# Gated-DeltaNet scan on eight cores: the two steps of a pair in adjoining slots instead of one step in every three slots

## The chip, the cores and the metric

One Trainium2 chip, all 8 NeuronCores of it. Each core works on one half of the output tokens of one of four batch entries; nothing is exchanged between cores. The metric is the device time in microseconds (us) of the slowest core, lower is better.

## The reference

One layer of a hybrid backbone. Tokens (256 of context, 4096 latent, 1024 wide) are normalised, modulated and projected; four heads run a bidirectional chunked gated DeltaNet, four heads a bidirectional retention; then an output projection, a SwiGLU and a final norm. The change is in the DeltaNet heads. Of them the reference computes, chunk after chunk:

```python
def step(S, xs):
    u_c, w_c, q_c, qk_c, k_c, gl = xs
    v_new = u_c - einsum('bhck,bhkv->bhcv', w_c, S)
    o = einsum('bhck,bhkv->bhcv', q_c, S) + einsum('bhij,bhjv->bhiv', qk_c, v_new)
    S = gl * S + einsum('bhck,bhcv->bhkv', k_c, v_new)
    return S, o
```

u, w come from a triangular solve inside each chunk. The kernel takes chunks of 128 tokens, 34 of them, once forward and once backward.

## The kernel before, in words

**Stages.** Conditioning and norms; then the four DeltaNet heads (`*_gdn`, from 227 us to some 940 us of the trace); then retention (`*_sums`, `*_outs`); then output projection and feed-forward (`*_ffn`). A core keeps 16 chunks (OWN0 to OWN1, 2 to 18) as its own; forward it scans chunks 0 to 17, backward all 34.

**Groups and steps.** `gdn_groups()` (L155) pairs chunks: a group is two neighbouring chunks of one direction, 26 groups to a head. Each group goes through levels 0 to 9, one level per slot: decay, scores, then seven rounds of inverting a triangular matrix by doubling (TensorE product, ScalarE copy `Xs`, TensorE product, VectorE merge by mask, L137), and last the product `WT`. A step of the scan takes one chunk of each direction that is still running, with the state in `Sf` (f32) and `Sb` (bf16). Steps 0 to 17 of a head carry both directions, steps 18 to 33 only the backward one. Steps 2a and 2a+1 take the two chunks of the same group in each direction. Of steps 2 to 17 the forward chunk is an own one, of steps 18 to 33 the backward chunk: these have an output.

**The plan.** `gdn_plan()` (L182) is an order written out ahead. Time is counted in slots; group N starts at slot 3N, so three slots (a "three", numbered k within the head when group k starts in it) hold one level each of groups k, k-1, k-2 and the tenth level of k-3. `at` maps a slot to its step. Slots of kind 0, 1 and 2 (the slot's place in its three) have fixed programs on every engine: `pe_slot0..2`, `act_slot0..2`, `dve_slot0..2`, `pool_slot0..2`. `every` is 3. For steps below 18 the distance of the odd step to the even one is `lag` = 3, and they stand in kind 1: one step in each three from three 4 on. For the others it is 1: the even step in kind 1, the odd one in kind 2. A head lasts 78 slots, 26 threes; the last steps of a head reach into the first threes of the next.

**What a step issues.** TensorE: `pe_y`, two products a direction into bank 4 (after `Sb` of the step before) and for an own chunk one with `Sb` and `qT`; later in the slot `pe_kv`, one product a direction into bank 5, which waits for `yb` and, where the step before had an output, for VectorE to have added that (`o_dve`); in the next slot `pe_o`, one product, which waits for `Sf` of the step (`Sf_ok`). ScalarE: `act_y` (bank to `yb`), `act_o` (scaled output part). VectorE: `dve_states`, for each direction one instruction that makes `Sb` and one that makes `Sf` (L131), and in the next slot `dve_o`, which adds into `oacc`. GpSimd adds only outputs of the backward direction.

**Orders that matter here.** TensorE in a slot of kind 2: step, level 2 (with key transposes), post of the next head's convolution (a product with `ksq` or transposes of `vF`), output, levels 8 and 5 first parts, convolution of the next head, update (`pe_kv`), level 8, convolution, level 5. In kind 0: levels 0, 3, output, step, level 9, projection of the next head, level 6, update, and on. In kind 1: output, step, level 1, projection, gates, levels 7 and 4, update, and on. The first part of level k reads the merge of level k-2. VectorE in kind 2: `ktg`, output, merge 1, `vtok` (when the next head converts v), states, merges 7 and 4. In kind 0: output, convolution's silu, states, merges 5 and 2. In kind 1: output, scores, states, merges 6 and 3, gate `zs`. Gates of z are in threes 8, 10, 12 and 14 (`ZG`), in kind 1. While a head is scanned, projection and convolution of the next head run in the same slots: k and q in threes 0 to about 14, v from 14 on. In head 3 there is no next head; instead `pe_modulate` has two f32 products in each slot from 8 to 71.

Of the kernel before, what the change touches and what calls it, by code (L numbers as in the profile page):

```python
# [181 lines left out]
def gdn_plan(groups, steps, every=3):  # L182


    NG, NS = len(groups), len(steps)
    at = {}
    t = -1
    for h in range(4):
        for i, st in enumerate(steps):
            lag = 3 if i < 18 else 1  # L190
            t = max([t + 1] + [every * (NG * h + a["n"]) + 10 + (i % 2) * lag for a in st])
            at[t] = (h, i)
    span = every * NG
    plan = []
    for slot in range(t + 3):
        live = []
        for N in range(4 * NG):
            if 0 <= slot - every * N <= 9:
                live.append((N, N // NG, groups[N % NG], slot - every * N))
        h = min(slot // span, 3)  # L200
        plan.append(dict(h=h, rel=slot - span * h, live=live, y=at.get(slot), o=at.get(slot - 1), sq=at.get(slot - 2)))
    return plan


def build():
# [26 lines left out]
    with top:  # L232
# [160 lines left out]

        groups, steps = gdn_groups()
        plan = gdn_plan(groups, steps)
        NG, NST = len(groups), len(steps)

# [1987 lines left out]
```

How the kernel before makes its waits and increments, by code:

```python
    def wait_ge(self, sem, value):  # L75
        if self.real is None or self.had.get(sem.num, 0) >= value:
            return
        self.had[sem.num] = value
        if not self.carries:
            self.real.wait_ge(sem, value)
            return
        if self.ahead:
            self.stand_alone()
        self.ahead = (sem, value)
# [1 line left out]
    def stand_alone(self):  # L86
        if self.alone is None:
            self.alone = self.real.wait_ge(*self.ahead)
        else:
            self.alone.wait_op(self.ahead[0], self.ahead[1], "sem-ge")
            self.alone = None
        self.ahead = None
# [361 lines left out]
        def end_of(e, k):  # L454
            e.drain().then_inc(*stage.up((k, e.real is None)))
            e.wait_ge(stage.sem, 4 * k)
# [2 lines left out]
        def sp_program(sp):  # L460
# [10 lines left out]
            sp.dma_start(abT[:], adabT[:, :]).then_inc(*d_bias.dma())  # L471
            sp.dma_start(gm[:, 0:8], gmixT[:, :]).then_inc(*d_bias.dma())
            sp.dma_start(gm[:, 8:16], gffnT[:, :]).then_inc(*d_bias.dma("bias"))
            for c in range(NCH):
                if c >= 6:
                    sp.wait_ge(*xn.at(c - 6))
                sp.dma_start(xts[c % 6][:], xs[c * 128:(c + 1) * 128, :]).then_inc(*d_xt[c % 6].dma(c))
                if c == 5:
                    sp.dma_start(lmf[:], cst[:, CB_LM * 128:(CB_LM + 14) * 128]).then_inc(*d_lmf.dma("lmf"))
            sp.wait_ge(stage.sem, 4 * 1)
            for q in range(16):
                if q >= 2:
                    sp.wait_ge(*adp.at(q - 2))
                elif q:
```

## Time and profile before

| | us |
|---|---|
| median of 3 runs | 1855.26 (1853.11 to 1988.49) |
| the profiled execution, own time | 1853.26 |
| its span, slowest core (core 0) | 1851.6 |
| its other cores' spans | 1827.7 to 1848.7 |
| start of the first decay of head 0 to that of head 3's last group, core 0 | 227.9 to 933.0 |

The span reaches from the first to the last instruction of the slowest core; the execution's own time has 1.7 us around it. Engines are PE (TensorE), DVE (VectorE), ACT (ScalarE), POOL (GpSimd). Matmul records last longer than the array is held, as they overlap; what a product costs is read from the starts of neighbours. A few matmul records are missing from the trace; there a start-to-start distance holds one more product than is listed.

### The profile page before, as it was taken

The page shows a single profiled execution, that of the slowest core. Times are in us where ns is not written, and L with a number is a line of the kernel's source. Part 1 is how long each engine was busy: PE and PEld are TensorE (multiplying, and loading weights), DVE is VectorE, ACT ScalarE, POOL GpSimd, SP SyncE. Part 2 cuts the span into 40 slices and gives each one's busy share as a digit, 9 for nine tenths or more (in the row PEclk, how much of TensorE's full clock was granted, in tenths as well). Part 3 has the DMA queues.
Part 4 walks back from the last instruction along what each step waited for, and adds up shares of the span by engine and source line. Part 5 has one row for each costly group of instructions (what it writes and reads, how often), then busy time and mean ns, then how long its engine had stood idle before and what let it go on. Part 6 is the DMA issues. An engine that isn't in the chain of part 4 may idle for free. (4 is left out here: it accounts for less than half of the span.)

```text
span 1851.6 us, 35510 instructions; the slowest of 8 cores (1827.7 to 1851.6 us)
## 1 busy us (share of the span) xinstructions
PE 1585.3 (86%) x14022; PEld 1005.4 (54%) x14174; DVE 1012.4 (55%) x2653; ACT 889.7 (48%) x2265; POOL 559.7 (30%) x766
## 2 busy tenths in 40 slices
PE   6448999999998999899948967962788999999998
PEld 1434567667765766556727856851343444444443
DVE  0432367887798879766743684575345232232212
ACT  2743466777677667644561472372333233242211
POOL 0011243354425333322234665663011011021110
PEclk9558999999999999999968997995899999999999
DMA  9750100100100000233313101004899599498591
GB/s 289 215 120 1 18 2 8 13 8 2 19 2 8 2 8 2 85 100 104 104 20 54 24 1 24 1 1 130 184 201 209 128 114 137 114 119 121 92 124 46
DMA packets 156628, 136.66 MB, mean 74 GB/s; under 512 B 22320, under 2 KB 139824, under 8 KB 156464
## 3 DMA queue, kind: packets, MB, share of 16 engines
q0 software_dynamic: 118816, 55.68, 25.1%
q1 hardware_dynamic: 37648, 78.70, 13.3%
q8 instruction: 114, 1.87, 0.4%
q14 instruction: 50, 0.41, 0.1%
HBM read 181.65 MB, written 8.39 MB: 103 GB/s over the span
## 5 line engine op out<-in xcount | busy, mean ns | idle before, releaser
L137 DVE CAST_PREDICATED yT<-lm,bank 128x256 bf16<-128x256 uint8 (+1 forms) x728 | 281.7, 409 | 124.6 <-PE bank L106 120.8
L106 PE MATMUL bank<-yT,wst 128*128 128x512 bf16 x1380 | 311.6, 383 | 14.6 <-DMA wst<-w_fi 11.1
L106 PEld LDWEIGHTS bank<-yT,wst 128*128 128x128 bf16 x1408 | 138.2, 99 | 181.5 <-issue 16.3
L115 ACT CAST Xs<-bank 128x256 bf16<-128x256 f32 x624 | 206.7, 377 | 45.3 <-PE bank L106 42.4
L146 POOL DMA_DIRECT2D wst<-w_fi x88 | 77.9, 891 | 438.2 <-PE bank L106 432.0
L106 PE MATMUL bank<-hT,wqk 128*128 128x512 bf16 (+2 forms) x677 | 188.1, 366 | 3.0 <-ACT Lrow L115 1.2
L121 DVE TENSOR_TENSOR aT<-bank,sg 128x512 bf16<-128x512 f32 x88 | 60.9, 692 | 227.6 <-PE bank L106 192.4
L106 PEld LDWEIGHTS bank<-yT,Xs 128*128 128x128 bf16 x1248 | 103.0, 97 | 134.4 <-ACT Xs L115 86.2
L106 PE MATMUL bank<-yT,Xs 128*128 128x64 bf16 x1248 | 155.1, 195 | 20.0 <-ACT Xs L115 16.9
L106 PE MATMUL bank<-yT,Mn 128*128 128x128 bf16 x1248 | 157.3, 221 | 10.8 <-DVE yT L137 1.7
L112 ACT ACTIVATE sg<-bank 128x512 bf16<-128x512 f32 x88 | 52.5, 597 | 226.5 <-PE bank L106 226.3
L121 POOL TENSOR_TENSOR Ks<-ktg,neG 128x256 bf16<-128x256 bf16 x104 | 63.8, 614 | 313.3 <-DVE ktg L118 308.5
L106 PE MATMUL bank<-wfo,aT 128*128 128x512 bf16 x690 | 151.9, 379 | 0.7
L106 PE MATMUL bank<-rwk,hT 128*128 128x256 bf16 x1088 | 129.0, 279 | 17.7 <-DMA rwk<-w_in 17.7
L106 PE MATMUL bank<-Xs,yT 128*128 128x64 bf16 x1040 | 129.9, 193 | 0.0
L106 PEld LDWEIGHTS bank<-rwk,hT 128*128 128x128 bf16 x1088 | 107.8, 100 | 32.3 <-DMA rwk<-w_in 17.9
L115 ACT CAST yT<-bank 128x256 bf16<-128x256 f32 (+2 forms) x188 | 86.7, 461 | 74.4 <-PE bank L106 68.2
L112 ACT ACTIVATE fsq<-x 128x1024 bf16<-128x1024 f32 x32 | 33.7, 1054 | 172.3 <-DVE x L121 172.3
L106 PEld LDWEIGHTS bank<-yT,Mn 128*128 128x128 bf16 x1248 | 87.4, 98 | 50.5 <-DVE yT L137 32.4
L106 PEld LDWEIGHTS bank<-wfo,aT 128*128 128x128 bf16 x704 | 68.9, 98 | 83.1
L121 DVE TENSOR_TENSOR rts<-bank,cs_sb 128x256 f32<-128x256 f32 x200 | 70.8, 417 | 60.8 <-PE bank L106 54.1
L112 ACT ACT_TABLE_LOAD x74 | 94.9, 1283 | 8.6 <-PE bank L106 6.3
(243 smaller groups left out, 3358.9 us busy)
## 6 DMA issues: line engine op xcount, KB each, us to landing
wst<-w_fi POOLq DMA_DIRECT2D x88, 512.0 KB, 9.9
xt<-xs SPq DMA_DIRECT2D x34, 512.0 KB, 6.9
ob<-w_fo SPq DMA_DIRECT2D x22, 512.0 KB, 8.4
kT<-ada_w SPq DMA_DIRECT2D x8, 1024.0 KB, 5.1
vtok<-ada_w SPq DMA_DIRECT2D x8, 1024.0 KB, 5.2
x<-xo SPq DMA_DIRECT2D x16, 512.0 KB, 9.9
out<-ob SPq DMA_DIRECT2D x16, 512.0 KB, 2.9
adw<-ada_w SPq DMA_DIRECT2D x2, 2048.0 KB, 13.7
```

The source lines that it names most:

```text
L106: return self.carry(self.real.matmul(out, lhsT, rhs, start=start, stop=stop)) if self.real else Nothing()
L112: return self.carry(self.real.activation(out, in_, func, **kw)) if self.real else Nothing()
L115: return self.carry(self.real.copy(out, in_)) if self.real else Nothing()
L121: return self.carry(self.real.tensor_tensor(out, a, b, op)) if self.real else Nothing()
L137: return self.carry(self.real.copy_predicated(out, mask, data)) if self.real else Nothing()
L146: return self.real.dma_start(out=out, in_=in_)
```

## The change

The distance of the odd step to the even one becomes 1 for all steps. In slots of the head, steps 0 to 33 stood at 13, 16, 19, 22, ... 61, 64, then 65, 66, 67, 68, 70, 71, 73, 74 and so on to 86; they now stand at 13, 14, 19, 20, 25, 26, ... 61, 62, then 64, 65, 67, 68, 70, 71 and so on to 86. So threes 4, 6, ... 20 hold two steps (kinds 1 and 2), threes 5, 7, ... 19 none; three 21 holds steps 18 and 19 (17 and 18 before), three 22 steps 20 and 21 (19, 20 and 21 before). From step 22 on all is as before. No instruction is added or removed.

```diff
     for h in range(4):
         for i, st in enumerate(steps):
-            lag = 3 if i < 18 else 1
+            lag = 1
             t = max([t + 1] + [every * (NG * h + a["n"]) + 10 + (i % 2) * lag for a in st])
             at[t] = (h, i)
```

## Rows read from the trace of the kernel before

**Rows 1.** Engines in two of the four heads' stretches (1, 3), core 0

```profile
core 0: us, PE busy (x) PEld busy (x) DVE busy (x) ACT busy (x) POOL busy (x), PEclk, DMA share, GB/s
402.00:578.00 176.00, 165.06 (x2095) 119.46 (x2124) 145.60 (x446) 126.67 (x386) 72.80 (x116) 1.00 0.07 8
754.00:940.00 186.00, 175.29 (x1950) 111.00 (x1950) 130.75 (x410) 96.83 (x320) 51.69 (x93) 1.00 0.28 92
```

**Rows 2.** What TensorE waited for, 227 to 940 us: total, times, longest

```profile
PE bank L106 <- ACT Xs L115: 15.9, 38, 0.7
PE bank L106 <- DVE oacc L121: 2.9, 14, 0.5
PE bank L106 <- DVE Sf L131: 2.0, 7, 0.3
```

**Rows 3.** Timeline of PE, head 1, threes 8 and 9: start, us

```profile
453.78 0.28 PE L106 MATMUL bank<-yb,yT 128*128 128x128 bf16 x2
...
458.02 0.22 PE L106 MATMUL bank<-yT,Xs 128*128 128x64 bf16 x2
...
458.97 0.27 PE L106 MATMUL bank<-yT,Mn 128*128 128x128 bf16 x2
459.08 0.27 PE L106 MATMUL bank<-yT,Ks 128*128 128x128 bf16 x2
...
459.40 0.28 PE L106 MATMUL bank<-yT,Mn 128*128 128x128 bf16 x2
```

**Rows 4.** Timeline of VectorE, same stretch

```profile
454.09 0.60 DVE L131 SCALAR_TENSOR_TENSOR Sb<-Sf,eGl,bank 128x128 bf16<-128x128 f32 x2 [0.57 <-PE bank L106]
454.62 0.60 DVE L131 SCALAR_TENSOR_TENSOR Sf<-Sf,eGl,bank 128x128 f32<-128x128 f32 x2
455.13 0.41 DVE L137 CAST_PREDICATED yT<-lm,bank 128x256 bf16<-128x256 uint8 x1
...
458.27 0.29 DVE L137 CAST_PREDICATED yT<-lm,bank 128x128 bf16<-128x128 uint8 x1 [0.23 <-PE bank L106]
```

**Rows 5.** Timeline of PE where a pair stands already, end of head 0

```profile
392.31 0.23 PE L106 MATMUL bank<-yb,qkr 128*128 128x128 bf16 x1 [0.31 <-DVE Sf L131]
...
397.06 0.22 PE L106 MATMUL bank<-yb,yT 128*128 128x128 bf16 x1 [0.18 <-DVE oacc L121]
```

**Rows 6.** Timeline of VectorE, head 1, three 9 (its step in kind 1)

```profile
460.48 0.78 DVE L137 CAST_PREDICATED yT<-lm,bank 128x256 bf16<-128x256 uint8 x2 [0.46 <-PE bank L106]
```

**Rows 7.** Timeline of PE, same three

```profile
460.62 0.22 PE L106 MATMUL bank<-vtok,yT 128*128 128x128 bf16 x1
...
460.89 0.28 PE L106 MATMUL bank<-kT 128*128 128x128 bf16 x2
...
461.33 0.39 PE L106 MATMUL bank<-yT,Mn 128*128 128x128 bf16 x4
...
463.03 1.02 PE L106 MATMUL bank<-cstf,ksq 128*128 128x1 f32 x8 [0.16 <-ACT yT L115]
```

**Rows 8.** Timeline of PE, head 1, three 18 (the next head's v)

```profile
527.36 0.22 PE L106 MATMUL bank<-yb,qkr 128*128 128x128 bf16 x1
527.68 0.63 PE L106 MATMUL bank<-yT,Mn 128*128 128x128 bf16 x4
```

**Rows 9.** Timeline of VectorE, same three

```profile
527.21 0.76 DVE L137 CAST_PREDICATED yT<-lm,bank 128x256 bf16<-128x256 uint8 x2
...
528.59 0.68 DVE L121 TENSOR_TENSOR vtok<-bank,nk 128x512 bf16<-128x512 bf16 x1
529.19 0.28 DVE L137 CAST_PREDICATED yT<-lm,bank 128x128 bf16<-128x128 uint8 x1
```

**Rows 10.** Timeline of VectorE, head 3, three 10

```profile
828.59 0.28 DVE L121 TENSOR_TENSOR oacc<-bank,oacc 128x128 f32<-128x128 f32 x1
```

**Rows 11.** Timeline of PE, head 3, three 10

```profile
828.04 0.60 PE L106 MATMUL bank<-cstf,yT 2*128 2x2 f32 x4
```

**Rows 12.** Timeline of PE, head 1, three 15 (tables are loaded on ScalarE)

```profile
504.60 0.20 PE L106 MATMUL bank<-yT,Xs 128*128 128x64 bf16 x1 [0.69 <-ACT Xs L115]
```

## Prediction, before the changed kernel was run

> **What bounds the kernel now.** I read the page first (busy shares, the chain that ended last), then the windows of the four heads, then what TensorE waited for in them, and then the timelines of TensorE and VectorE slot by slot in five threes. The change touches the scan alone, from 227 to 940 us, 713 of 1852 us. In a head TensorE is busy 165 of 176 us and, in head 3, 175 of 186, with a granted clock of 1.00, the full 2.4 GHz; VectorE 146 and 131 us [rows 1]. So TensorE is the bound, and the whole prize or price is in its waits: about 11 us a head by the busy time. The waits by name are short and many: 15.9 us in 38 for `Xs` of ScalarE, 2.9 us for `oacc` and 2.0 us for `Sf` of VectorE [rows 2]. Short waits hide in starts: a 128-column product holds the array 0.055 us, one of 64 columns 0.03, one of 512 columns 0.21 (distances of neighbours' starts, as 458.97 and 459.08 for two of 128 [rows 3]).
>
> The work of the head is the same before and after. What changes is where in the slots a step stands, and for the clock of a slot two things count: whether the step's own chain (update on TensorE, four merges of state on VectorE, output on TensorE) is shorter than the work that stands between, and whether the level merges behind it come late.
>
> **The change part by part.** 18 steps of each head (0 to 17) are concerned: the odd one of each pair moves from kind 1 of the odd three into kind 2 of the even three. I call the even three heavy, the odd three light. Each step costs TensorE about 0.28 us for its five products of `pe_y` (460.62 to 460.89 [rows 7]), 0.11 for the two of `pe_kv` and 0.06 for `pe_o`: 0.45 us that the heavy three gains and the light three loses, if TensorE waits for nothing.
>
> *The chain of the second step.* From the start of `pe_kv` at 453.78 [rows 3] the first `Sb` starts 0.31 us later, the four state merges start 0.26 apart, the last ends at 455.22, 1.44 us after the update began, and the next merge starts at 1.35 [rows 4]. Now take a heavy three with the next head's k or q in it. The update of the odd step stands where at 458.02 level 8 begins. From there to the end of level 3 of the next slot (458.97 and 0.11 on) TensorE has 1.06 us of work [rows 3], and 0.11 of the update: at 1.17 us it wants `pe_o`, but `Sf` is there at 1.44 and some 0.06 for the signal. A wait of 0.33. Level 9 (`Ks`) wants merge 7, which now queues behind the states: it starts at 1.35 and takes 0.29 [rows 4], so TensorE may go at 1.70 and comes at 1.56: 0.14 more. Level 6 wants merge 4 (starts at 1.55, takes 0.41): 2.02 against 2.03, nothing. Together 0.47 us, and nothing behind takes it back: the levels of that slot all move along.
>
> The rows show this wait where pairs stand already: late in head 0, with one direction only (two merges fewer, 0.52 us less) and no convolution between, `pe_o` waited 0.31 for `Sf`, and `pe_kv` 0.18 for `oacc` [rows 5]. With one direction and the convolution there the sum gives no wait, and in those threes none is listed.
>
> The Trainium skill, "VectorE: DVE Perf Modes", section "The DRAIN you can't avoid", has the next VectorE instruction begin only when the pipe of the one before has emptied. By that the four merges would take 4 x 0.34, `Sf` would be there 0.24 later, and 15 heavy threes would cost 3.6 us more. Two `Sb` in 0.60 us, where one takes 0.34 [rows 4], say that they overlap here, and the sum goes by the row.
>
> *The light three.* VectorE has four merges less and ScalarE two copies less, but the levels are a chain from slot to slot, and TensorE comes earlier to it. Merges 5 and 2 run from 460.48 to 461.26 [rows 6] and are due at 461.33, where levels 7 and 4 start [rows 7]. Without `pe_y` TensorE reaches level 4 at 461.16 and must wait until 461.32: of 0.28 us saved 0.12 are left. Update and output go in full: 0.29 saved in all. The wait of 0.16 for the copy of the projection stays (463.03 [rows 7]); it follows the projection.
> A pair of this kind: 0.45 + 0.47 - 0.29 = +0.63 us. There are 4 in each of heads 0 to 2 (threes 6 to 13): 12 x 0.63 = +7.6. The pair of threes 4 and 5 has steps 0 and 1, which have no output, but in VectorE the tail of the head before stands there too: I take +0.5, three times +1.5.
>
> *Threes 16 to 19, with v.* In the heavy one TensorE already waits in kind 2: the output starts at 527.36 and level 8 only at 527.68, 0.26 lost, and level 5 again, since merges 6 and 3 run until 527.97 behind the states of kind 1 [rows 8, 9]. `pe_y` of the second step falls into these waits and costs nothing. `vtok` holds VectorE to 529.19 [rows 9], so the states start 0.1 to 0.2 later: 0.17 of work and some 0.6 of waits are added. In the light three the states of kind 1 are gone, and with them those two waits (0.26 and 0.2), and 0.29 of work: -0.75. Six pairs at 0; between -0.4 and +0.5 each if a wait falls otherwise.
>
> *Threes 14 and 15.* Three 14 has no convolution, so the waits are longer (some 1.1), but in three 15 TensorE stands 0.69 us for `Xs` anyway, behind the tables that ScalarE loads [rows 12], and the states of kind 1 go. I take -0.3 each, three times -0.9.
>
> *Threes 20 to 22.* Step 17 updates one direction only (two merges), and three 22 loses the third step that it had. -0.3 in each of four heads, -1.2.
>
> *Head 3.* No next head, so in kind 2 little stands between level 5 and the update. The update waits for `oacc` of the even step, and in the z threes VectorE makes `zs` first: `oacc` starts at 828.59 and takes 0.28 [rows 10], where the work behind the update now starts at 828.04 [rows 11]. So it moves to 828.93 and 0.11 more: +1.0, `pe_y` being absorbed. With 0.06 of output and -0.31 for the light three, +0.75; four such pairs, +3.0. `Sf` is no matter here: the f32 products of two slots stand between. The two early pairs +0.3 each, +0.6; threes 16 to 19 at 0.
>
> GpSimd, SyncE and every DMA keep their order; the ring of six groups is read to slot 6a+14 in place of 6a+16 and refilled at 6a+18, so no wait comes from it. `Sb` for the second `pe_y` is ready 0.91 us after the first update begins [rows 3, 4], and TensorE has 0.7 to 1.7 us of work there: at worst 0.2, in the v threes, where it is covered.
>
> Sum: 7.6 + 1.5 - 0.9 - 1.2 + 3.0 + 0.6 = +10.6 us on the profiled execution's 1853.26: **1863.9**. The median of the runs stands 2.0 us above that execution; I leave the sum at 1864.
>
> **The rivals.** *A, VectorE in series (slower).* The place is kind 2 of every heavy three, the price the four merges of state and the addition, 1.04 + 0.2, with the light threes giving nothing back because their levels are a chain. 36 pairs x 1.24 = +45 us, 1898. It decides from 1.03 us a pair on (37 us are 2%). For it: VectorE runs without a gap from 527.21 to 529.47 [rows 9]. Against: in the k and q threes it idles 0.2 to 0.6 us several times in a three [rows 4], and TensorE's work covers 1.17 of the 1.44.
> *B, the light threes give back more (faster).* If the two copies that ScalarE saves shorten the `Xs` waits (15.9 us [rows 2]) and the waits in kind 2 vanish in every light three, a pair is worth -0.4: 36 of them -14, 1839. For it: rows 8. Against: the wait at 463.03, and level 4 that is due at once.
> *C, TensorE's order doesn't matter.* Waits that are added and removed cancel: 1853 to 1857. Against it: the listed wait for `Sf` in existing pairs [rows 5].
> That the steps don't move is excluded: both steps of a pair read the same groups, ready in the slot before the even one.
>
> **How the numbers follow.** Forecast 0.58 (1857 to 1880), C 0.22, B 0.13, A 0.07. Between the bounds: if the chain's wait is twice what I find, 21 us; if the light threes save all of 0.45 and the v pairs 0.4, the sum is near +3. For 8 in 10 I take 1847 to 1881, which leaves out the far half of B and most of A. Over 2% (37 us, about what a measurement of this kernel can tell from no change) faster needs more than the waits in the scan hold: 0.01; slower only A at its full price: 0.04; within 2% 0.95.
>
> **What would show it.** In the changed profile the waits of TensorE for `Sf` should grow from 2.0 us in 7 to some 5 to 8 us in over 20, those for `oacc` from 2.9 to 5 or more, in head 3. From decay to decay a heavy k/q three should be about 0.9 us longer and a light one 0.3 shorter, a pair +0.6; a v pair the same as before within 0.3. Head 3 should be some 3 us longer, heads 0 to 2 some 2 to 3 each. Wrong I am if heavy and light threes change by the same amount (C), if light v and k threes lose over 0.8 (B), or if a pair costs over 1 us (A). Beyond 940 us nothing should change.

## The result and the profile after

| | before | after |
|---|---|---|
| ratio of after to before, 95% interval | | 1.0036, [1.0018, 1.0053] |
| the profiled execution, own time, us | 1853.26 | 1862.12 |
| its span, slowest core, us | 1851.6 (core 0) | 1860.5 (core 1) |
| start of the first decay of head 0 to that of head 3's last group, that core | 705.2 | 715.9 |
| the same distance, median of 8 cores | 706.0 | 716.2 |

The changed kernel is slower by 0.36%, 6.7 us of 1855 (3.3 to 9.8 by the interval): a loss, and far inside the 2%. The ratio leaves out the executions, of either kernel, in which the cores of a die showed a lower clock than the others and took some per cent longer. Of the 8.9 us between the two spans the scan has +10.7, the work ahead of it -2.4 and the work behind it +0.5. The last two differ from core to core and run to run by several us in either kernel, so the steadiest reading is the length of the scan by core: 705.2 to 708.1 before, 714.5 to 716.9 after, +10.2 in the median. All times below are starts on the slowest core of the run named, so only distances compare. I take a three from the start of one decay (level 0, ScalarE's first operation of a group) to the next.

What TensorE waited for from 227 to 950 us, after (the scan ends 8 us later than before, and the stretch is 10 longer): total, times, longest.

```profile
PE bank L106 <- ACT Xs L115: 12.6, 32, 0.7
PE bank L106 <- DVE oacc L121: 9.0, 25, 1.3
PE bank L106 <- DVE Sf L131: 5.2, 25, 0.4
PE bank L106 <- DVE yT L137: 4.9, 22, 0.4
```

Before, that last wait was, from 227 to 940 us:

```profile
PE bank L106 <- DVE yT L137: 1.5, 6, 0.4
```

Against this and [rows 2] the three waits for VectorE went from 2.9, 2.0 and 1.5 us to 9.0, 5.2 and 4.9: +12.7. ScalarE's `Xs` gave 3.3 back. These four are not the whole account: all listed waits of TensorE between the first and the last decay together are 25.3 us before and 32.3 after, +7.0. The waits for ScalarE's copy of the projection (2.3 us in 12) are all but gone from the list, since they fell from 0.16 to some 0.11 us each and the list starts at 0.15, and the work that moved with the step counts too. So the list says where TensorE waits; what a three costs is read from the decays. VectorE's and ScalarE's busy times stayed within 5 us and 1 us (1007.4 for 1012.4, 889.1 for 889.7).

The decays that open threes 8, 9 and 10 of head 1, before and then after:

```profile
452.14 0.40 ACT L112 ACTIVATE Dec<-bank 128x256 f32<-128x256 f32 x1
460.25 0.40 ACT L112 ACTIVATE Dec<-bank 128x256 f32<-128x256 f32 x1
467.07 0.40 ACT L112 ACTIVATE Dec<-bank 128x256 f32<-128x256 f32 x1
```

```profile
453.68 0.40 ACT L112 ACTIVATE Dec<-bank 128x256 f32<-128x256 f32 x1
462.62 0.40 ACT L112 ACTIVATE Dec<-bank 128x256 f32<-128x256 f32 x1
469.16 0.40 ACT L112 ACTIVATE Dec<-bank 128x256 f32<-128x256 f32 x1
```

The heavy three went from 8.11 to 8.94 (+0.83), the light one from 6.82 to 6.54 (-0.28): the pair +0.55 on these two cores. In that heavy three, TensorE from the odd step's update on, and VectorE beside it, both after:

```profile
459.74 0.27 PE L106 MATMUL bank<-yb,yT 128*128 128x128 bf16 x2
...
460.81 0.27 PE L106 MATMUL bank<-yT,Mn 128*128 128x128 bf16 x2
461.23 0.23 PE L106 MATMUL bank<-yb,qkr 128*128 128x128 bf16 x1 [0.15 <-DVE Sf L131]
461.43 0.28 PE L106 MATMUL bank<-yT,Ks 128*128 128x128 bf16 x2
...
461.77 0.28 PE L106 MATMUL bank<-yT,Mn 128*128 128x128 bf16 x2
```

```profile
460.05 0.61 DVE L131 SCALAR_TENSOR_TENSOR Sb<-Sf,eGl,bank 128x128 bf16<-128x128 f32 x2 [0.34 <-PE bank L106]
460.58 0.60 DVE L131 SCALAR_TENSOR_TENSOR Sf<-Sf,eGl,bank 128x128 f32<-128x128 f32 x2
461.09 0.61 DVE L137 CAST_PREDICATED yT<-lm,bank 128x128 bf16<-128x128 uint8 x2
```

This is the chain of the prediction. Counted from the update at 459.74: the first `Sb` at 0.31, merge 7 at 1.35, the output at 1.49 (forecast 1.50), level 9 at 1.69 (1.70), level 6 at 2.03 (2.03). The wait shown behind `Sf` is 0.15, because a listed wait begins where the record before it ends; TensorE could have started the output at 1.18 (two products of 0.055 behind 460.81), so it lost 0.31 there.

The same in every pair, at full clock, in us against before (head 0 is as heads 1 and 2, but for +0.47 in 4/5):

| threes | 4/5 | 6/7 | 8/9 | 10/11 | 12/13 | 14/15 | 16/17 | 18/19 | 20 to 22 | head |
|---|---|---|---|---|---|---|---|---|---|---|
| heads 1, 2 | +0.61 | +0.38 | +0.55 | +0.54 | +0.48 | -0.51 | -0.14 | -0.07 | -0.18 | +1.7 |
| head 3 | +0.69 | +0.32 | +1.08 | +1.02 | +0.68 | +0.17 | +0.17 | +0.17 | +0.18 | +4.5 |

Head 3, three 10 after: the odd step's update on TensorE, and ahead of it VectorE's gate and addition.

```profile
834.89 0.27 PE L106 MATMUL bank<-yb,yT 128*128 128x128 bf16 x2 [0.95 <-DVE oacc L121]
```

```profile
833.66 0.69 DVE L131 SCALAR_TENSOR_TENSOR zs<-th,bank 128x512 bf16<-128x512 f32 x1
...
834.47 0.28 DVE L121 TENSOR_TENSOR oacc<-bank,oacc 128x128 f32<-128x128 f32 x1
```

### The profile page after: what moved, and what is told of

It is laid out like the page before. It is cut to its first block and busy times, and to the rows that moved or that the text cites. A ratio compares the mean times of both kernels' runs of the same rounds, so it can differ in the third digit from the quotient of the medians.

```text
span 1860.5 us, 35668 instructions; the slowest of 8 cores (1833.6 to 1860.5 us)
## 1 busy us (share of the span) xinstructions
PE 1609.7 (87%) x14174; PEld 1010.9 (54%) x14174; DVE 1007.4 (54%) x2653; ACT 889.1 (48%) x2265; POOL 558.6 (30%) x766
## 5 line engine op out<-in xcount | busy, mean ns | idle before, releaser
L106 PE MATMUL bank<-hT,wqk 128*128 128x512 bf16 (+2 forms) x736 | 204.7, 370 | 1.2 <-ACT Lrow L115 1.2
L106 PE MATMUL bank<-yT,g 128*128 128x512 bf16 (+2 forms) x400 | 106.2, 379 | 0.0
```

Source lines behind the costliest of these rows:

```text
L106: return self.carry(self.real.matmul(out, lhsT, rhs, start=start, stop=stop)) if self.real else Nothing()
```

## The experiments

The theory: the loss is the four merges of state of the odd step (`Sb`, `Sb`, `Sf`, `Sf`) in VectorE's queue ahead of what TensorE is due to read, and in head 3 the gate ahead of `oacc`. The rivals: the loss lies in TensorE's own order, or in something global (clock, ring of groups).

**e1, head 3 as before.** The changed kernel with

```diff
-            lag = 1
+            lag = 3 if h == 3 and i < 18 else 1
```

> The changed kernel, but in head 3 alone the odd step stands three slots after the even one again. My theory (a step in kind 2 costs by the waits behind its own update, head by head): heads 0 to 2 as in the changed kernel, 1.6 to 2.9 us each over the kernel before; head 3 exactly as in the kernel before, so 4.5 us come back and the scan is 5 to 8 us over the kernel before. Rival (what is lost is lost once, at the hand-over from one head to the next or to retention): head 3 stays longer than before by 2 us or more.

Measured: 1860.11 us, the scan +6.1 in the median. Decays of threes 10, 11 and 12 of head 3, after and then e1:

```profile
828.16 0.41 ACT L112 ACTIVATE Dec<-bank 128x256 f32<-128x256 f32 x1
838.59 0.41 ACT L112 ACTIVATE Dec<-bank 128x256 f32<-128x256 f32 x1
845.50 0.41 ACT L112 ACTIVATE Dec<-bank 128x256 f32<-128x256 f32 x1
```

```profile
827.25 0.41 ACT L112 ACTIVATE Dec<-bank 128x256 f32<-128x256 f32 x1
836.44 0.41 ACT L112 ACTIVATE Dec<-bank 128x256 f32<-128x256 f32 x1
843.57 0.41 ACT L112 ACTIVATE Dec<-bank 128x256 f32<-128x256 f32 x1
```

After 10.43 and 6.91, e1 9.19 and 7.13, which is to 0.01 what the kernel before has; the pairs of heads 0 to 2 stay as after, but that all eight cores have a stretch of lower clock in threes 14/15 (see the last section). Head 3's loss belongs to its own pairs, and the heads before don't hand it on.

**e2 and e3, one more merge in the odd step.** A copy of the forward `Sf` merge into a bf16 tile `dup` that nothing reads, in steps 1, 3, ... 15 (step 17 has no forward merge): e2 is the changed kernel with it, e3 the kernel before.

```diff
+                    if to is Sf and i % 2 and i < 18 and d == 0:
+                        dve.scalar_tensor_tensor(dup[:], Sf[...][:, d, :], eGl[...], kv, ALU.mult, ALU.add)
```

> The changed kernel with one more VectorE instruction of the state merges' form (its result is not used) ahead of the Sf merges of each odd step from 1 to 15, 32 in all. My theory (in the k and q threes TensorE waits for the end of the chain of state merges, nothing between gives it back): each of the pairs 4/5 to 12/13 of heads 0 to 2 grows by the 0.26 us of one merge, 15 pairs, +3.9 us; the v pair 16/17 by 0.26 too; the pairs of head 3 by 0 to 0.1, as there the f32 products cover Sf; 14/15 by 0 (ScalarE's tables). In all +4 to +6 over the changed kernel. Rival A (VectorE's busy time is what counts, wherever it stands): +0.26 in every pair, head 3 too, +8.3 us. Rival C (only TensorE's own order of work counts): 0.

> The kernel before with the same additional instruction ahead of the Sf merges of each odd step from 1 to 15. My theory: in the k and q threes of heads 0 to 2 the step stands in kind 1, where the post of the convolution (0.89 us of TensorE) covers the merges behind it: 0 us in threes 5 to 13. In threes 15 and 17, where TensorE already waits for merges 6 and 3, +0.2 to 0.26 each. In all +1.5 to +3 over the kernel before. Rival A: +0.26 in each, +8.3 us. Rival C: 0.

Decays of threes 8, 9 and 10 of head 1, e2 and then e3:

```profile
458.47 0.40 ACT L112 ACTIVATE Dec<-bank 128x256 f32<-128x256 f32 x1
467.67 0.40 ACT L112 ACTIVATE Dec<-bank 128x256 f32<-128x256 f32 x1
474.21 0.40 ACT L112 ACTIVATE Dec<-bank 128x256 f32<-128x256 f32 x1
```

```profile
449.18 0.40 ACT L112 ACTIVATE Dec<-bank 128x256 f32<-128x256 f32 x1
457.30 0.40 ACT L112 ACTIVATE Dec<-bank 128x256 f32<-128x256 f32 x1
464.15 0.40 ACT L112 ACTIVATE Dec<-bank 128x256 f32<-128x256 f32 x1
```

e2: 9.20 and 6.54, the heavy three 0.26 longer than after, the light one equal. One merge, 0.26 us: VectorE's queue sets the end there, merge for merge. The wait for `Sf` (227 to 960 us) is longer in as many places:

```profile
PE bank L106 <- DVE Sf L131: 10.7, 25, 0.6
```

e3: 8.12 and 6.85, +0.04 for the same merge, as with the step in kind 1 there is room. That holds to three 11. In threes 13, 15, 17 and 19 of heads 0 to 2, and in most odd threes of head 3, the merge costs 0.25 in the kernel before too, where I had looked for it only behind v; there the odd step in kind 1 was on VectorE's edge already. In head 3 of e2 threes 6 to 11 are unchanged, so `Sf` is no matter there, as forecast; but pairs 4/5 and 14/15 to 18/19 of head 3 are 0.18 to 0.26 dearer, where I had expected 0 to 0.1, and 14/15 of heads 0 to 2 are 0.14 dearer for the expected 0. At full clock the merges so make some 6.5 us, a little over the expected 4 to 6. The scan of e2 is 9.5 us longer than after in the median, and the run took 1875.88: the rest is lower clock (below), 5 to 7 stretches a core in six of the cores, 2 and 3 in the other two, for 1 to 3 after.

**e4, the update first.** In kind 2 `pe_update` stands ahead of the convolution's first product (three products of 512 columns), which then covers the merges.

```diff
-            pe_next_conv(pe, sl, 0)
             pe_update(pe, sl)
+            pe_next_conv(pe, sl, 0)
```

> The changed kernel with the update (pe_kv) ahead of the first part of the convolution in kind 2, for all steps. That puts 0.65 us more of TensorE's work between the update and the output of the next slot, where I find 0.47 us of waits for Sf and merge 7. My theory: the k and q pairs of heads 0 to 2 go from +0.5 to about +0.1 against the kernel before, the v pairs from -0.1 to about -0.3, head 3 (which has no convolution) stays at +4.5; in all some 5 us less than the changed kernel, 1 to 3 us over the kernel before by the trace. Rival (the wait is only moved: the update now waits for oacc, as VectorE comes to it late): pairs stay within 0.15 us of the changed kernel's, and the wait for oacc grows by what the wait for Sf loses.

Measured: 1.0063, [1.0046, 1.0080]. The wait for `Sf` is back at the 2.0 us of the kernel before, and that for `oacc` came in its place:

```profile
PE bank L106 <- DVE oacc L121: 15.5, 56, 1.3
PE bank L106 <- DVE Sf L131: 2.0, 6, 0.4
```

The update comes 5.83 us into three 8 of head 1, and the level before it ends at 5.41: 0.42 lost for what was won behind. Pair 8/9 is +0.48 (after +0.55), 16/17 -0.28, but 20 to 22 +0.55 (after -0.18). My expectation fell. The rival's stood for the pairs up to 18/19; it had nothing for 20 to 22. The step has two ends that VectorE holds, `oacc` in front of the update and `Sf` behind it; to move the update only trades them.

**e5, the gate a slot later.** In head 3 `zs` goes behind `oacc` of the next slot.

```diff
-            if s in ZG:
+            if s in ZG and h < 3:
                 dve_z(dve, h, s)
...
             dve_output(dve, sl)
+            if h == 3 and s - 1 in ZG:
+                dve_z(dve, h, s - 1)
```

> The changed kernel, but in head 3 VectorE makes the gate's zs (0.69 us) after it has added the output of the even step (oacc), not before. My theory (in head 3 the update of the odd step waits for oacc, and oacc stands behind zs): the pairs 8/9, 10/11 and 12/13 of head 3 go from +1.08, +1.02 and +0.68 against the kernel before to 0.3 to 0.5, and TensorE's wait for oacc of up to 1.3 us is gone from them; pairs without a gate and heads 0 to 2 stay. Rival (the wait is the states' length, as in the other heads): these pairs change by less than 0.2 us.

```profile
PE bank L106 <- DVE oacc L121: 6.5, 24, 0.5
```

The longest wait fell from 1.3 to 0.5 us, and pairs 8/9 to 14/15 of head 3 from +1.08, +1.02, +0.68, +0.17 to +0.57, +0.42, +0.17, -0.30, 2.1 us together. So half of head 3's loss is the gate in front of `oacc`. The scan is 2.3 us shorter than after in the median; the run took 1865.09 us, and a single time says nothing of 2 us.

**e6, the output late.** In kind 0 `pe_output` goes behind level 6, so that TensorE doesn't stand before `Sf`.

```diff
             pe_group(pe, sl, 3)
-            pe_output(pe, sl)
             pe_step(pe, sl)
...
             pe_group(pe, sl, 6)
+            pe_output(pe, sl)
```

> The changed kernel with the output (pe_o) in kind 0 behind levels 9 and 6, not ahead of them, so that nothing on TensorE waits for Sf ahead of the merges. My theory (two waits stand behind each other, and merge 7 is queued behind the states on VectorE as Sf is): the wait for Sf goes, but level 9 then waits for merge 7 by as much, and the k and q pairs of heads 0 to 2 stay within 0.1 us of the changed kernel's +0.36 to +0.62. Rival (the wait for Sf alone is the loss): these pairs fall to +0.1 to +0.2.

```profile
PE bank L106 <- DVE yT L137: 15.0, 47, 0.6
```

No wait for `Sf` is left in the k and q threes; the waits for merges went from 4.9 to 15.0 us, and pair 8/9 is +0.63, no better than after; 12/13 is +0.77 for +0.48, outside what I had expected, and the scan is 2.8 us longer than after. Merge 7 is behind the states in VectorE's queue, and level 9 wants it at once.

**e9, the merges first.** What e6 left: VectorE in kind 2 makes merges 7 and 4 ahead of the states, and the output of kind 0 moves behind the projection on TensorE and behind the silu on VectorE. The core of it:

```diff
+            dve_level(dve, sl, 7)
+            dve_level(dve, sl, 4)
             dve_states(dve, sl, (Sb, Sb_ok), (Sf, Sf_ok))
-            dve_level(dve, sl, 7)
-            dve_level(dve, sl, 4)
```

> The changed kernel with both things that waited behind the odd step's update taken out of its way: in kind 2 VectorE does merges 7 and 4 ahead of the states, and in kind 0 the output stands late on TensorE (behind the projection's fourth product) and behind the silu on VectorE. My theory (waits for Sf and merge 7 together make 0.47 us): the k and q pairs of heads 0 to 2 fall from +0.54 to +0.2 to +0.35 against the kernel before (0.16 of work that the light three does not give back, and up to 0.2 of wait for Sf, which now ends 0.9 us later), the v pairs from -0.1 to about -0.4, the gate pairs of head 3 stay near +1.0, since they wait for oacc. In all 2 to 4 us under the changed kernel and still over the kernel before by the trace. Rival (the second step costs by something else in its slot, as its products or the copies on ScalarE): the k and q pairs stay at +0.5 or more.

VectorE from the end of three 8 into three 9 of head 1, and what TensorE waited for:

```profile
463.25 0.29 DVE L137 CAST_PREDICATED yT<-lm,bank 128x128 bf16<-128x128 uint8 x1 [0.41 <-PE bank L106]
463.80 0.42 DVE L137 CAST_PREDICATED yT<-lm,bank 128x256 bf16<-128x256 uint8 x1 [0.26 <-PE bank L106]
464.14 0.60 DVE L131 SCALAR_TENSOR_TENSOR Sb<-Sf,eGl,bank 128x128 bf16<-128x128 f32 x2
464.66 0.60 DVE L131 SCALAR_TENSOR_TENSOR Sf<-Sf,eGl,bank 128x128 f32<-128x128 f32 x2
465.18 0.68 DVE L131 SCALAR_TENSOR_TENSOR kT<-th,bank 128x512 bf16<-128x512 f32 x1
465.77 0.28 DVE L121 TENSOR_TENSOR oacc<-bank,oacc 128x128 f32<-128x128 f32 x1
465.97 0.76 DVE L137 CAST_PREDICATED yT<-lm,bank 128x256 bf16<-128x256 uint8 x2
```

```profile
PE bank L106 <- DVE Sf L131: 10.8, 27, 0.7
PE bank L106 <- DVE oacc L121: 8.8, 24, 1.3
```

Measured: 1.0054, [1.0040, 1.0068]. The heavy three is +0.30 in place of +0.83, so the waits of the chain are out of it. But VectorE now idles 0.41 and 0.26 for levels 7 and 4, and then the states push the silu and merges 5 and 2, which levels 7 and 4 of the next slot read (merges 5 and 2 start at 465.97 and end at 466.73, and these levels come at 466.44 and are through at 466.91): the light three is +0.21 in place of -0.28, and the pair +0.51. In head 3, where nothing else stands there, the odd step's output waits 0.74 us for `Sf` in seven pairs, and the head loses 9.9 us. My +0.2 to +0.35 for the pair missed, and so did -0.4 for the v pairs (-0.19) and +1.0 for the gate pairs (+1.9 in 8/9): I had freed one place in the queue and not asked who stands behind the next.

**e7, the late pairs alone.** The kernel before, with pairs in threes 14 to 19 of heads 0 to 2 only, where they had come out below zero.

```diff
-            lag = 3 if i < 18 else 1
+            lag = 3 if i < (18 if h == 3 else 10) else 1
```

> The kernel before, but in heads 0 to 2 steps 10 to 17 stand as in the changed kernel (pairs 14/15, 16/17, 18/19 and threes 20 to 22). By the trace these were -0.51, -0.14, -0.07 and -0.18 at the full clock: my theory gives -0.9 a head, -2.7 us over all, unless the clock falls at threes 14/15 as it did in some heads of the changed kernel (+1.37 each). So -2.7 to +0 against the kernel before; every other pair and head 3 as in the kernel before. Rival (gains of the late pairs hang on delays of the early ones): these pairs lie at 0 or above.

Measured: 0.9983, [0.9964, 1.0002], the scan 703.6 in the median, -2.4. Threes 14 to 22 gained 0.51, 0.14, 0.07 and 0.18 a head, just the table's values, and nothing else moved. It is the best version of the study, some 3 us of 1855, and the interval doesn't quite exclude that it is none.

**e8, the same with the idle of three 15 filled.** e7 with 14 products of 128 columns, whose result nothing reads, ahead of level 6 in kind 0 of three 15, to ask whether TensorE's idle there brings the clock down.

```diff
+            if sl["h"] < 3 and sl["rel"] == LN:
+                for _ in range(14):
+                    pe.matmul(banks[4][:, 384:512], idb[:], hT[:, 0, 0:128])
             pe_level(pe, sl, 6)
```

> The same with 14 more products of 128 columns on TensorE (result not used, 0.78 us by 0.056 each) in three 15 ahead of level 6, where TensorE waits for ScalarE behind the table load anyway. If the idle time there is what brings the granted clock down to 0.5: no core shows a fall in threes 14/15 of heads 0 to 2, and -2.7 us come in full (or up to 0.3 a head less, where the products outlast the wait). Rival (the clock falls by the load before, not by the idle time): falls at 14/15 in as many cores as without them.

Measured: 0.9997, [0.9985, 1.0010]. The filler outlasted the wait: threes 14/15 are 0.63 us a head dearer than in e7, where I had allowed 0.3. The clock fell at threes 14/15 in 2 of 8 cores, in e7 in 3 of 8, in one profiled execution each: inconclusive.

## Why the prediction was right or wrong

**Right.** The forecast was 1864, with 8 chances in 10 for 1847 to 1881 and 0.95 for a change within 2%; the profiled execution took 1862.12, and the ratio puts the median near 1862. The place (TensorE's waits for VectorE in the scan), the sign and the chain that makes the wait, term by term to 0.01 us, are as forecast: `Sf` from 2.0 in 7 to 5.2 in 25, `oacc` to 9.0 (forecast 5 or more), the heavy k/q three +0.83 (+0.9), the light one -0.28 (-0.29). That the waits follow from VectorE's queue is shown by e2 (0.26 for 0.26) beside e3 (0.04); that the four gate pairs of head 3 hang on `oacc` behind `zs` by e5, which took 2.1 of their +3.0 away. Rival C (TensorE's order doesn't matter) is out: heavy and light threes went opposite ways. Rival B is out in the k and q threes and partly true in 14/15. Rival A, 1.03 us a pair and more, is reached by pair 8/9 of head 3 only; yet e9 bears out its mechanism at under half its price: in both places of the queue that were tried for the four merges, something due stands behind them.

**In part luck.** By heads the forecast missed: heads 0 to 2 were to be 2 to 3 us longer each and are 1.1 to 1.7, head 3 some 3 and is 4.5. The two misses cancel in the sum. So do those inside the gate pairs of head 3: the sum is the forecast +3.0, but for +0.75 each they gave +1.08, +1.02, +0.68 and +0.17. And two slips are covered by the result: the sum of +10.6 was added to the profiled execution, and 1864, taken as the median, is only 8.7 above the median before; the lower bound, put near +3, comes to about +5 by its own terms (0.16 off 15 to 21 light threes and 0.4 off six v pairs).

The rule on the drain in the Trainium skill, "VectorE: DVE Perf Modes", section "The DRAIN you can't avoid", weighed ahead of the run, would have had the four merges take 1.36 us and the output start 0.24 later than it did. In the row of after they take 1.04, from 460.05 to 461.09, and the output came at 1.49. The same section adds that an instruction which isn't held starts earlier, and by its next one ("Two Vector instructions with no wait between them") these, all over the same partitions, aren't held; with that the trace agrees.

**Mis-sized terms.**
- The k and q pairs, +7.6 forecast for twelve, come to +5.8. Pairs 8 to 13 are 0.08 to 0.15 short. In the kernel before, the convolution's first product in kind 2 stood some 0.1 for VectorE, and I counted the added `pe_y` in full there. Pair 6/7, +0.38, is 0.25 short; there the wait for the copy of `u` takes up `pe_y`. Both are read from the timelines and no run isolates them.
- Threes 14/15: -0.51 each for -0.3 (-1.5 for -0.9); 16 to 19: -0.1 each for 0 (-0.6). The light three gains 0.79 (-0.75 was forecast for the v threes), and the heavy one costs 0.28 in 14. Rival B's point, and I gave it too little there.
- Threes 4/5: +0.6 in heads 1 and 2 and +0.5 in head 0 for +0.5 each, together +1.7 for +1.5.
- Threes 20 to 22: -0.18 in heads 0 to 2 and +0.18 in head 3, for -0.3: together -0.4 for -1.2. I take it that the third step which three 22 gives up costs little where nothing of a next head stands beside it; no run shows that.
- Head 3: its early pairs +1.0 for +0.6, and 16 to 19 +0.3 for 0.

The sum at full clock is 5.8 + 1.7 - 1.5 - 0.6 - 0.4 + 3.0 + 1.0 + 0.3 = +9.3, for the +10.6 of the forecast. The scan of the median core lost 10.2. A term that the forecast put at nothing, without a reason, is the clock. With every three taken from its fastest core the scan is 9.0 us longer than before (the 0.3 to the sum is in the first threes of head 0, which vary). What the cores stand above that is 1.6 us in the median before and 2.8 after, nearly all of it in threes with a stretch of lower clock: +1.2. Such stretches did not become more (21 in the eight scans before, 19 after), but some of them stand where they cost more, as the last section shows.

**Open.** Why the whole gives +6.7 us (up to 9.8) where every core's scan gives some 10. It isn't the choice of the slowest core: averaged over all eight cores the span went from 1841.4 us (36 runs) to 1848.7 (4 runs), +7.3. The work ahead of the scan and behind it varies by core and run by more than the difference, and no run takes it apart.

## What to carry to other kernels

Before two steps of a recurrence are put together to save a handover, count the run of instructions that they leave in the queue of the second engine, and ask for each consumer of the first engine how much of its own work is left when that run ends: here 1.17 us of work against a chain of 1.44 made 0.47 of the +0.63 forecast for a pair. The other 0.16 is work of the heavy three that the light one doesn't give back. To reorder inside the slot then only passes the wait to the next consumer (e4, e6 and e9 each removed the wait that was named and got another); to apply the change only where the measured pair is below zero (e7) keeps the gain, some 3 us that the interval doesn't quite tell from none. A doubled instruction, once in each version, is the cheapest test of who sets the end: 0.26 us for 0.26 on the path, 0.04 off it.

## What the runs showed of the hardware

The granted clock falls to about half, the 1.2 GHz level, for short stretches inside the scan, in the kernel before too: 1 to 5 times a core in the profiled executions of before and after, mostly at the handover from head to head (threes 24 to 3). The changed kernel has a new place, threes 14/15, where ScalarE loads tables: none of the 8 cores had a fall there before, four after, all eight in e1, none in e9. Another is three 13 of head 3: no core before, one after (1.3 us), all eight in e2. Core 1 of after has one in head 0 and none in head 1, at the same point of the same code:

```profile
core 1: us, PE busy (x) PEld busy (x) DVE busy (x) ACT busy (x) POOL busy (x), PEclk, DMA share, GB/s
325.00:328.00 3.00, 2.38 (x33) 1.95 (x29) 2.80 (x10) 2.62 (x7) 1.83 (x3) 1.00 0.00 0
328.00:331.50 3.50, 3.45 (x21) 1.97 (x22) 1.19 (x5) 1.96 (x8) 1.66 (x3) 0.52 0.89 81
503.54:506.54 3.00, 2.38 (x33) 1.95 (x29) 2.80 (x10) 2.62 (x7) 1.82 (x3) 1.00 0.00 0
506.54:510.04 3.50, 3.46 (x34) 1.89 (x35) 2.13 (x7) 2.58 (x11) 1.67 (x3) 1.00 0.90 80
```

In the first pair TensorE idled 0.62 us and then ran at 0.52; in the second, the same stretch of the next head, it idled 0.62 too and the clock stayed. The fall cost 1.37 us: pair 14/15 is +0.86 in head 0 against -0.51 in head 1. At the handover one costs 0.5 to 1.1.

Threes 14/15 and then three 24 of head 1, in the kernel before (core 0) and then after (core 1); none of the four stretches has a fall:

```profile
496.54:511.52 14.98, 12.93 (x182) 9.95 (x183) 11.43 (x37) 11.45 (x32) 6.74 (x10) 1.00 0.39 37
563.10:569.21 6.11, 4.90 (x70) 3.29 (x68) 5.17 (x17) 4.23 (x18) 2.96 (x7) 1.00 0.47 47
```

```profile
499.65:514.12 14.47, 13.33 (x184) 9.93 (x183) 11.40 (x37) 11.38 (x32) 6.73 (x10) 1.00 0.40 39
565.31:571.41 6.10, 4.89 (x70) 3.28 (x69) 5.17 (x17) 4.23 (x17) 2.94 (x7) 1.00 0.48 47
```

The Trainium skill, "TensorE: Matmul & The Clock Gate", section "Part 1: The HAM clock gate (the "warmup" mystery)", ties this clock to how busy TensorE has been. The handover agrees: in three 24 TensorE is busy 4.90 of 6.11 us, the least of the scan. Threes 14/15 don't: they were the less busy before, 12.93 of 14.98 us, without a fall in any core, and are 13.33 of 14.47 after, with four. That one stretch has a fall and its twin in the next head doesn't, at the same idle time, is not explained by any run here, and e8, which was to test it, left the question open.
